# Expert weights by row step: one slot for both experts, loaded as two transfers of 1 MB

## The edit

A chunk now holds one row step of gate-up weights for both experts, or two row steps of down weights for both. It is filled by two transfers of 1 MB, one for each expert, of 8 KB per partition. TensorE gives a slot back after each row step of gate-up, and after every second of down, instead of two slots together after twice as many. A slot's semaphore counts 32 for each filling. In the last pair only the last two chunks come in halves by column, as before. The extra blocks, which run only if tokens are left over, load whole chunks of one expert as before. The diff, cut to its core:

```diff
-LAST_WHOLE = 2 * GU_CHUNKS - 2
+LAST_WHOLE = PAIR_CHUNKS - 2
+PIECE = GU_ROWS * FF
...
             s = sem_of(c)
-            count = n * 32 + (filled[s] + 16 * (c // MOE_RING + 1))
+            count = n * 64 + (filled[s] + 32 * (c // MOE_RING + 1))
             pe.wait_ge(slot_full[s], count if more16 is None else more16 + count)
...
-            def load_chunk(c, e, j, first=False):
-
-                dst, full = moe_slot(c, first), first_full(c) if first else slot_full[sem_of(c)]
-                if j < GU_CHUNKS:
-                    sp.dma_start(dst, gu_t[j][:, bass.ds(e, 1), :].rearrange("p e n -> p (e n)")
-                                 ).then_inc(full, 16)
-                else:
-                    sp.dma_start(dst, down_t[j - GU_CHUNKS][:, bass.ds(e, 1), :].rearrange("p e n -> p (e n)")
-                                 ).then_inc(full, 16)
+            def load_chunk(c, experts, first=False):
+
+                dst, full = moe_slot(c, first), first_full(c) if first else slot_full[sem_of(c)]
+                rows_t, i = (gu_t, c) if c < KD else (down_t, c - KD)
+                at = slice(PIECE * (i % 2), PIECE * (i % 2) + PIECE)
+                for h in range(2):
+                    sp.dma_start(dst[:, PIECE * h:PIECE * h + PIECE],
+                                 rows_t[i // 2][:, bass.ds(experts[h], 1), at].rearrange("p e n -> p (e n)")
                                  ).then_inc(full, 16)
...
             def load_pair(n, experts):
                 for c in range(PAIR_CHUNKS):
                     sp.wait_ge(chunk_used, n * PAIR_CHUNKS + (USED_MIXER + c - MOE_RING + 1))
-                    load_chunk(c, experts[c % 2], c // 2)
+                    load_chunk(c, experts)
...
                 for j in range(KD):
-                    i, k = j // GU_ROWS, j % GU_ROWS
                     if j % 4 == 0:
                         pe.wait_ge(S["xe_ready"], 2 * n + (j // 4 + 1))
-                    if last and 2 * i >= LAST_WHOLE:
-                        for h in range(2):
-                            last_piece_ready(pe, 2 * i + h, k, more16)
-                    elif k == 0:
-                        for h in range(2):
-                            pair_chunk_ready(pe, n, 2 * i + h, more16, first)
+                    pair_chunk_ready(pe, n, j, more16, first)
                     for q in range(4):
                         for h in range(2):
-                            mm = pe.matmul(bank[q][side(h), :], xe[:, j, side(h)],
-                                           moe_slot(2 * i + h, first)[:, 2 * FF * k + 512 * q:2 * FF * k + 512 * q + 512],
+                            at = PIECE * h + 512 * q
+                            mm = pe.matmul(bank[q][side(h), :], xe[:, j, side(h)], moe_slot(j, first)[:, at:at + 512],
                                            start=False, stop=(j == KD - 1))
-                            if q == 3 and k == GU_ROWS - 1:
-                                mm.then_inc(chunk_used, 1)
                         if j == KD - 1 and q < 3:
                             mm.then_inc(S["gu_psum"], 1)
+                    mm.then_inc(chunk_used, 1)
...
+            def down_row(f, h, half, first=False):
+
+                at = PIECE * h + D * (f % 2) + 512 * half
+                return moe_slot(KD + f // 2, first)[:, at:at + 512]
...
             def down(n, more16, first=False):
 
                 for f in range(KD):
-                    j, k = f // DOWN_ROWS, f % DOWN_ROWS
-                    if k == 0:
-                        for h in range(2):
-                            pair_chunk_ready(pe, n, 2 * (GU_CHUNKS + j) + h, more16, first)
+                    if f % 2 == 0:
+                        pair_chunk_ready(pe, n, KD + f // 2, more16, first)
...
                     for half in range(2):
                         for h in range(2):
-                            w = moe_slot(2 * (GU_CHUNKS + j) + h, first)
-                            mm = pe.matmul(bank[4 + half][side(h), :], actT[:, f, side(h)],
-                                           w[:, D * k + 512 * half:D * k + 512 * half + 512],
+                            mm = pe.matmul(bank[4 + half][side(h), :], actT[:, f, side(h)], down_row(f, h, half, first),
                                            start=False, stop=(f == KD - 1))
-                            if k == DOWN_ROWS - 1 and half == 1:
-                                mm.then_inc(chunk_used, 1)
+                    if f % 2 == 1:
+                        mm.then_inc(chunk_used, 1)
```

More of the change, by code:

```diff
@@ L427, in extra_chunk_ready @@
             s = sem_of(c)
-            pe.wait_ge(slot_full[s], i * 16 + (filled[s] + 32 * HALF + 16))
+            pe.wait_ge(slot_full[s], i * 16 + (filled[s] + 64 * HALF + 16))
         s_in_full = [sem("s_in_full0"), sem("s_in_full1")]
@@ L490, in chunk_ready @@
             pe.wait_ge(slot_full[n % MIX_RING], full_at[n])
-        filled += [-16, -16, 0, 0, 0, 0]
+        filled += [-32, -32, 0, 0, 0, 0]
         def moe_slot(c, first=False):
@@ L512, in pair_chunk_ready @@
                 before_it = {"a": filled[0], "b": 16}[i] if i in ("a", "b") else 0
-                pe.wait_ge(first_full(c), before_it + 16 * FIRST_SLOTS[:c + 1].count(i))
+                pe.wait_ge(first_full(c), before_it + 32 * FIRST_SLOTS[:c + 1].count(i))
                 return
             s = sem_of(c)
-            count = n * 32 + (filled[s] + 16 * (c // MOE_RING + 1))
+            count = n * 64 + (filled[s] + 32 * (c // MOE_RING + 1))
             pe.wait_ge(slot_full[s], count if more16 is None else more16 + count)
+        LAST_HALVES = 3
         def last_piece_ready(pe, c, piece, more16):
@@ L522, in last_piece_ready @@
                 s = sem_of(c)
-                pe.wait_ge(slot_full[s], more16 + ((NP - 1) * 32 + filled[s] + 16 * (c // MOE_RING + 1)))
+                pe.wait_ge(slot_full[s], more16 + ((NP - 1) * 64 + filled[s] + 32 * (c // MOE_RING) + 16))
             else:
[L525 to L530, removed]
+                pe.wait_ge(slot_full[LAST_HALVES], filled[LAST_HALVES] + 32)
         def last_bank(k):
@@ L617, in _ @@
                     sp.dma_start(dst, src).then_inc(slot_full[n % MIX_RING], 16)
-            def load_half(c, e, j, piece):
-                full = slot_full[second_half_of(c) if piece else sem_of(c)]
-                if j < GU_CHUNKS:
-                    at = slice(2 * FF * piece, 2 * FF * piece + 2 * FF)
-                    sp.dma_start(moe_slot(c)[:, at], gu_t[j][:, bass.ds(e, 1), at].rearrange("p e n -> p (e n)")
-                                 ).then_inc(full, 16)
-                elif j == GU_CHUNKS:
-                    at = slice(2 * D * piece, 2 * D * piece + 2 * D)
-                    sp.dma_start(moe_slot(c)[:, at], down_t[0][:, bass.ds(e, 1), at].rearrange("p e n -> p (e n)")).then_inc(full, 16)
-                else:
-                    at = slice(512 * piece, 512 * piece + 512)
-                    sp.dma_start(moe_slot(c).rearrange("p (k n) -> p k n", k=DOWN_ROWS)[:, :, at],
-                                 down_t[j - GU_CHUNKS][:, bass.ds(e, 1), :].rearrange("p e (k n) -> p (e k) n", k=DOWN_ROWS)[:, :, at]
-                                 ).then_inc(full, 16)
@@ L635, in load_chunk, with load_last_half @@
-            def load_chunk(c, e, j, first=False):
-                dst, full = moe_slot(c, first), first_full(c) if first else slot_full[sem_of(c)]
-                if j < GU_CHUNKS:
-                    sp.dma_start(dst, gu_t[j][:, bass.ds(e, 1), :].rearrange("p e n -> p (e n)")
-                                 ).then_inc(full, 16)
-                else:
-                    sp.dma_start(dst, down_t[j - GU_CHUNKS][:, bass.ds(e, 1), :].rearrange("p e n -> p (e n)")
-                                 ).then_inc(full, 16)
+            def load_last_half(c, e, piece):
+                full = slot_full[LAST_HALVES if piece else sem_of(c)]
+                at = slice(512 * piece, 512 * piece + 512)
+                sp.dma_start(moe_slot(c).rearrange("p (k n) -> p k n", k=DOWN_ROWS)[:, :, at],
+                             down_t[DOWN_CHUNKS - 1][:, bass.ds(e, 1), :].rearrange("p e (k n) -> p (e k) n", k=DOWN_ROWS)[:, :, at]
+                             ).then_inc(full, 16)
@@ L645, in _, with load_extra_chunk @@
+            def load_extra_chunk(c, e):
+                rows_t, i = (gu_t, c) if c < GU_CHUNKS else (down_t, c - GU_CHUNKS)
+                sp.dma_start(moe_slot(c), rows_t[i][:, bass.ds(e, 1), :].rearrange("p e n -> p (e n)")
+                             ).then_inc(slot_full[sem_of(c)], 16)
             sp.wait_ge(S["merged"], 8)
@@ L651, in _ @@
             for c in (0, 1, 6, 7, 4):
-                load_chunk(c, c % 2, c // 2, first=True)
+                load_chunk(c, (0, 1), first=True)
             sp.wait_ge(chunk_used, USED_MIXER)
             for c in (2, 3):
-                load_chunk(c, c % 2, c // 2, first=True)
+                load_chunk(c, (0, 1), first=True)
```

(77 more changed lines are left out.)

## The program it belongs to

```python
def moe_ffn(h, w_router, b_router, w_gu, b_gu, w_down, b_down):
    logits = jnp.dot(h.astype(f32), w_router.astype(f32)) + b_router.astype(f32)
    top_logit, top_e = lax.top_k(logits, TOP_K)
    gate = jax.nn.softmax(top_logit, axis=-1)
    ...
    def expert_block(args):
        xb, e = args
        gu = xb @ w_gu[e] + b_gu[e]
        glu = jnp.minimum(gu[:, 0::2], SWIGLU_LIMIT)
        lin = jnp.clip(gu[:, 1::2], -SWIGLU_LIMIT, SWIGLU_LIMIT)
        act = glu * jax.nn.sigmoid(SWIGLU_ALPHA * glu) * (lin + 1)
        return act @ w_down[e] + b_down[e]

    ys = lax.map(expert_block, (xs, block_e)).reshape(n_slots, D_MODEL)
    ys = (ys.astype(f32) * slot_gate[:, None]).astype(h.dtype)
    return jnp.zeros_like(h).at[slot_tok].add(ys)
```

## Where the time went without the edit

| what | value |
|---|---|
| time, median of 3 runs | 1468.93 us (1466.63 to 1472.8) |
| the profiled execution's own time | 1467.76 us |
| its span | 1465.6 us |
| TensorE matmul busy | 1389.4 us (95%) |
| DMA read from memory | 470.55 MB, 329 GB/s over the span |
| matmul, gate-up line 1482, weights in `ring_b` | 1168 records, 324.1 us, idle before them 38.2 us |
| matmul, down line 1688, weights in `ring` | 672 records, 198.6 us, idle before them 0.0 us |
| gate-up transfers into `ring_b` | 76 of 2048 KB, 16.6 us from issue to landing |
| chain that ended last | PE 69%, DMA 23% of the span |

### One profiled run, no edit

The page is one execution under the profiler, slowest core; times in us unless marked ns, Lnnn a source line. Parts: engine busy times, 40 slices in busy tenths (PEclk is TensorE's granted clock), DMA queues, the critical chain, the costliest instruction groups (busy, mean ns, idle before and its releaser), DMA issues.

```text
span 1465.6 us, 21942 instructions
## 1 busy us (share of the span) xinstructions
PE 1389.4 (95%) x8524; PEld 815.9 (56%) x8525; DVE 585.9 (40%) x1304; ACT 381.3 (26%) x643; POOL 206.9 (14%) x305
## 2 busy tenths in 40 slices
PE   7999999999999999999899899999999989889996
PEld 6998888888999444434434345343443443434432
DVE  6788887877443254312312123131221231212214
ACT  5557777766322241001001000010100100100002
POOL 4034454536810000000000000000000000000000
PEclk9999999999999999999999999999999999999999
DMA  8434555555454789999999999999999999999996
GB/s 263 133 121 151 150 178 153 173 169 147 158 158 144 316 344 386 428 429 429 428 428 429 429 428 426 429 427 386 424 428 428 429 428 429 429 428 428 428 424 235
DMA packets 124889, 482.91 MB, mean 330 GB/s; under 512 B 7197, under 2 KB 95325, under 8 KB 99929
## 3 DMA queue, kind: packets, MB, share of 16 engines
q1 hardware_dynamic: 86752, 459.16, 77.7%
q10 hardware_dynamic: 35904, 18.88, 4.4%
q0 software_dynamic: 2160, 3.87, 0.8%
HBM read 470.55 MB, written 11.34 MB: 329 GB/s over the span
## 4 chain that ended last, share of the span: by engine, by line
PE 69%; DMA 23%; DVE 3%; ACT 2%; issue 1%; SPq 1%; POOL 1%; ACTq 0%; POOLq 0%; DVEq 0%
DMA ring_b<-in_w_gu 19%; PE bank L1482 18%; PE bank L1688 11%; PE bank L1291 8%; PE bank L970 4%; PE bank L961 4%; PE bank L1409 4%; PE bank L942 3%; DMA ring<-in_w_gu 3%; PE bank L966 2%; PE bank L963 2%; PE bank L1520 2%; PE bank L1310 2%; PE bank L1200 1%; PE bank L1570 1%
## 5 line engine op out<-in xcount | busy, mean ns | idle before, releaser
L1482 PE MATMUL bank<-ring_b,xe 128*64 128x512 f32 x1168 | 324.1, 613 | 38.2 <-DMA ring_b<-in_w_gu 30.0
L1482 PEld LDWEIGHTS bank<-ring_b,xe 128*64 128x64 f32 x1168 | 103.7, 141 | 234.3 <-issue 233.5
L1482 PE MATMUL bank<-ring,xe 128*64 128x512 f32 x720 | 215.5, 596 | 3.1 <-DMA ring<-in_w_gu 3.1
L1688 PE MATMUL bank<-ring,actT 128*64 128x512 f32 x672 | 198.6, 595 | 0.0
L1821 ACT ACTIVATE swi<-swi 128x256 f32<-128x256 f32 x65 | 27.0, 417 | 549.0 <-DVE swi L2805 518.2
L2846 DVE TENSOR_TENSOR hid<-hid,bank 128x512 f32<-128x512 f32 (+1 forms) x90 | 57.7, 681 | 225.6 <-PE bank L1434 207.8
L1291 PE MATMUL bank<-rounded,ring_r 128*128 128x320 f32 x912 | 133.7, 307 | 1.7 <-DVE ring_r L2628 1.7
L1291 PEld LDWEIGHTS bank<-rounded,ring_r 128*128 128x128 f32 x912 | 132.8, 188 | 2.6 <-DVE ring_r L2628 2.4
L914 POOL TENSOR_TENSOR kept<-take 128x256 bf16<-128x256 bf16 x15 | 9.2, 612 | 829.6 <-PE bank L1670 829.6
L1482 PEld LDWEIGHTS bank<-ring,xe 128*64 128x64 f32 x720 | 68.4, 137 | 64.7 <-issue 64.7
L1688 PE MATMUL bank<-ring_b,actT 128*64 128x512 f32 x224 | 98.7, 594 | 4.0 <-ACT actT L2204 4.0
(11 more groups left out here) (421 smaller groups left out, 2026.6 us busy)
## 6 DMA issues: line engine op xcount, KB each, us to landing
ring_b<-in_w_gu SPq DMA_DIRECT2D x76, 2048.0 KB, 16.6
ring<-in_w_gu SPq DMA_DIRECT2D x48, 2048.0 KB, 16.7
ring<-in_w_down SPq DMA_DIRECT2D x45, 2048.0 KB, 18.1
ring<-in_w_in SPq DMA_DIRECT2D x32, 1024.0 KB, 5.4
ring_b<-in_w_down SPq DMA_DIRECT2D x15, 2048.0 KB, 15.8
arena<-in_state_ssm ACTq DMA_DIRECT2D x16, 512.0 KB, 4.9
out<-arena ACTq DMA_DIRECT2D x16, 512.0 KB, 3.6
ring<-in_w_branch_ssd SPq DMA_DIRECT2D x8, 1024.0 KB, 5.1
```

The costliest lines, as they stand in the source:

```text
L1482: mm = pe.matmul(bank[q][side(h), :], xe[:, j, side(h)], moe_slot(2 * i + h, first)[:, 2 * FF * k + 512 * q:2 * FF * k + 512 * q + 512], s ...
L1688: mm = pe.matmul(bank[4 + half][side(h), :], actT[:, f, side(h)], w[:, D * k + 512 * half:D * k + 512 * half + 512], start=False, stop=(f ...
```

## Expected

The prediction took the stream of expert weights to bound the kernel from about 570 us on. It summed 1468.9 + 20 - 3.5 - 3.5 = 1482 us, taken as 1481 because the 418 GB/s sample was short, range 1466 to 1490.

## Timing with the edit

Change in run time: +0.43%.

The changed kernel takes 1475.23 us (median of 13 runs, 1473.95 to 1477.43), beside 1468.84 us for 13 runs of the kernel before: 6.4 us more, a ratio of 1.0043 with a 95% interval of 1.0035 to 1.0052. It is slower, and clear of noise, but by 0.43%, less than the half per cent at which the forecast set the class that it held most likely.

The account below looks back on a forecast made before the run.

Parts of the forecast that it names:

- the class that it held most likely: Whole kernel: slower by over 0.5%, chance 0.65.
- one term: Expert weight stream, 570 to 1416 us: pieces of 8 KB lower 428 to 418 GB/s, 20 us more.
- The loss: Expert weight stream: a cost of each contiguous piece, paid by the whole stream once pieces halve to 8 KB; 20 us.
- The two gains: Earlier stream restart in the first pair, and the stall at the block with extra slots nearly absorbed; 3.5 us each.
- The earlier restart in the first pair: First pair: the first slot returns after one gate-up row step, not two, so the stream restarts 3.5 us earlier.
- The stall behind the block with the extra slots: There TensorE falls behind and the ring fills; one more slot in flight and a slower stream absorb nearly all 3.5 us.
- the stated range: Whole kernel: 1466 to 1490 us around the predicted 1481 us.
- the one that got 0.22: Whole kernel: time within 0.5% of before, chance 0.22.
- The rival that the forecast named: Steady stream stays at 428 GB/s, 418 belonging to the stream's end; only the gains remain, 1462 us; no separate chance given.

## Looking back

### Why the prediction was right in its mechanism and too high in one term

The main cause of the 6.4 us (1475.23 beside 1468.84 us) is the size of the contiguous pieces: with 8 KB in place of 16 KB per partition, the stream of expert weights, which sets the pace of nearly the whole expert part, runs at 422 in place of 428 GB/s. That costs 13 us; slots that come back earlier and a stall that all but goes away give some 7 back.

- **The loss was put in the right place.** The forecast was that halving the pieces slows the stream everywhere, while bytes and busy share stay the same. With transfers of 1 MB in pieces of 8 KB, in a kernel that is otherwise the old one, the steady stream fell to the same 422 GB/s, and the time rose from 1467.35 to 1478.96 us. With two thirds of the chunks in pieces of 4 KB, but as many transfers as before and the same order of reading, it fell to 415 GB/s, and the time rose to 1490.75 us. One further piece costs its engine 9.3 to 9.7 ns in all three kernels with smaller pieces (8 KB: 0.90 us per pair over 96 further pieces, with and without the finer return; 4 KB: 1.86 us over 192). The Trainium skill, in DMA: Bandwidth & Descriptors, section Measured (HBM→SBUF, 128 partitions, SWDGE, issued from GpSimd), puts the floor of a 4 KB transfer down to 64 packets at about 10.5 ns each. That is a figure per packet of a whole small transfer issued from GpSimd; whether it is the same cost as that of a further piece here, no run shows.
- **Its size was the term that was off.** The forecast took 418 GB/s from a single stretch of 16 us near the end of the old trace and made 20 us of it; it named the shortness of that stretch, but took only 1 us off for it. In 236 us of the steady part the new rate is 99.58 MB / 236 us = 421.9 GB/s, beside 428.4. The 358.4 MB that the old kernel streamed between 575 and 1416 us take 837 us at the 428.2 GB/s that it held there outside its stall, and 850 us at the new kernel's 421.6: 13 us, not 20. Four windows of 16 us in the old kernel's steady part read 426 to 432 GB/s, so such a window is up to 1% off, and the price itself was only 1.5%. The old trace held a better sample: its last transfers, pieces of 2 KB, ran at 386 GB/s. One engine of 16 moves 16 KB in 612 ns at 428 and in 679 ns at 386; that is 67 ns for seven further pieces, 9.6 ns each, and one further piece then gives 612 / 622 x 428 = 421 to 422 GB/s.
- **The two gains came, with the forecast sizes.** The earlier restart in the first pair was put at 3.5 us. The window from 530 to 575 us rose from 354 to 389 GB/s, (389 - 354) x 45 / 422 = 3.7 us; with the return put back to two slots at a time the window fell to 358, and the time rose by 2.3 us between the medians or 3.7 us by the ratios. The stall behind the block with the extra slots was put at 3.5 us: from 985 to 1065 us the stream ran at 407 of 428 before, 3.9 us lost, and at 420 of 422 after, 0.4 lost. Most of this needs no finer return: with the small transfers and the old return it was 413 of 422, 1.7 us lost, so about 2.2 us come with the slower stream, which lets TensorE fall behind less, and about 1.3 us with the finer return. The forecast named both causes and did not part them.
- **The sum.** 13 - 3.7 - 3.5 = about 6 us, beside 6.4 measured and 6.7 in the profiled spans. About 1 us is left, which lies after 1416 us, in the last pair; its cause stays open. The tail after the last matmuls on weights is the same, from 1452.80 to 1465.6 before, and from 1459.51 to 1472.3 after.
- **The outcome.** The time lies in the stated range, since the one term was 7 us too high and the others fitted. The class held most likely, slower by over half a per cent (0.65), did not come; slower by 0.43% lies in the one that got 0.22.
- **The rival that the forecast named**, that the low rate belonged to the end of the stream and not to the pieces, is ruled out by the steady windows in the middle of the stream: 422 GB/s with pieces of 8 KB, with and without the finer return, and 415 with pieces of 4 KB.

### What to carry to other kernels

Where a stream of transfers is the bound, a finer ring is not free even at pieces of 8 KB: work out the price from any smaller pieces that the trace already holds, over many pieces and not over a short window, and set it against the stalls that the finer ring can really remove. Here the finer return was worth 3 to 4 us at the start and about 1 us in the middle, once each, while the pieces cost 0.9 us in each pair, 13 us over the stream. A finer return that leaves the piece size alone would be the version to look for; it wasn't tried.

### What the hardware showed that was not expected

Splitting a load by partitions, with pieces left at 16 KB, halved the stream: transfers of 1 MB to 64 adjacent partitions ran at 213 GB/s with the DMA engines busy all the time (share 1.01), and the kernel took 2325.81 us. A busy share of 1.01 therefore does not say that the stream is at its best: it stood there at 428 and at 213 GB/s alike.

The price of a further piece was more alike than expected: 9.3 to 9.4 ns where each transfer reads only 8 KB per partition, and 9.7 ns where it reads 16 KB in one stretch and only its destination is cut into pieces of 4 KB.
